# Other byte offsets for the gates' buffers, and an unread transposition ahead of three TensorE stages

### What does this kernel compute?

```python
proj = x @ w_in                      # 2048 -> [q | k | v | rnn_x | rnn_y | gate_logits]
y_attn = sliding_window_attention(q, k, v, sinks) @ w_attn_proj
rx = causal_dwconv(rx, rnn_conv_w, rnn_conv_b)
hr = rg_lru(rx, lru_wa, lru_ba, lru_wi, lru_bi, lru_lambda)   # two gates: 16 blocks of 160x160
y_rnn = (hr * gelu(ry)) @ w_rnn_proj                          # 2560 -> 2048
g_attn, g_rnn = split(sigmoid(gl + b_gate))
x = layer_norm(ALPHA * x + (g_attn * y_attn + g_rnn * y_rnn) @ w_out)
up = x @ ffn_w_up                                             # 2048 -> 6144
gate = causal_dwconv(x @ ffn_w_gate, ffn_conv_w, ffn_conv_b)
x = layer_norm(ALPHA * x + (gelu(gate) * up) @ ffn_w_down)
```

### What was edited?

The gates' weight buffers (lru_w and its low part in the same place, lru_w_hi) start 320 bytes later, and xc_lo 512 bytes later, to make room. A helper turns the identity matrix through TensorE into PSUM bank 6, where nothing reads it; it is called once ahead of the g_t panels, once ahead of the attention projection and once ahead of FFN half 1.

```diff
-        lru_w = at("lru_w", BIG + 61440, [P, 2, LRU_TILES * P])
-        lru_w_lo = at("lru_w_lo", BIG + 61440, [P, 2, LRU_TILES * P], F32R)
-        lru_w_hi = at("lru_w_hi", BIG + 74752, [P, 2, LRU_TILES * P], F32R)
+        lru_w = at("lru_w", BIG + 61760, [P, 2, LRU_TILES * P])
+        lru_w_lo = at("lru_w_lo", BIG + 61760, [P, 2, LRU_TILES * P], F32R)
+        lru_w_hi = at("lru_w_hi", BIG + 75072, [P, 2, LRU_TILES * P], F32R)
 
         xc_hi = at("xc_hi", BIG + 56320, [P, GRP, T], F32R)
-        xc_lo = at("xc_lo", BIG + 88064, [P, GRP, T], F32R)
+        xc_lo = at("xc_lo", BIG + 88576, [P, GRP, T], F32R)
...
+        def settle():
+            nc.tensor.transpose(bank[6][:, 0:P], ident, ident)
...
             pe.wait_ge(g_lo, 4)
+            settle()
             with pe.Fori(0, 2) as i:        # g_t panels
...
             pe.wait_ge(o_lo, NH // 2 + 1)
+            settle()
             with pe.Fori(0, 2) as i:        # attention projection
...
             for half in range(2):
+                if half:
+                    settle()
                 with pe.Fori(0, 6) as i:    # FFN half
```

### What does the profiler show before the change?

One profiled execution on the slowest core, in us unless ns is written; L12 is line 12 of the kernel. 1 busy time (PEld: TensorE's weight loads), 2 busy tenths in 40 slices (PEclk: granted clock), 3 DMA queues, 4 the chain that ended last, 5 costly groups with the idle time before them and its releaser, 6 DMA issues.

```text
span 1729.3 us, 32111 instructions
## 1 busy us (share of the span) xinstructions
PE 1696.2 (98%) x13020; PEld 1618.0 (94%) x13020; DVE 1026.0 (59%) x1190; ACT 844.4 (49%) x1027; POOL 31.4 (2%) x30
## 2 busy tenths in 40 slices
PE   7999999999999999999999999999999999999996
PEld 7999999999999999999888999998889999999885
DVE  5695695444446666655557666665544555655556
ACT  5567566444446666644336444444333444444332
POOL 0000000000000000000000000000000000000002
PEclk9999999999999999999999999999999999999998
DMA  9464453656544344455754655565555555555551
GB/s 305 139 214 157 150 190 123 209 197 211 185 151 167 123 169 141 152 190 177 289 193 148 194 194 194 192 240 192 192 191 186 193 185 180 193 183 183 194 194 73
DMA packets 157142, 317.15 MB, mean 183 GB/s; under 512 B 6008, under 2 KB 11800, under 8 KB 156312
## 3 DMA queue, kind: packets, MB, share of 16 engines
q1 hardware_dynamic: 157080, 316.28, 54.8%
HBM read 314.16 MB, written 2.10 MB: 183 GB/s over the span
## 4 chain that ended last, share of the span: by engine, by line
PE 93%; DVE 3%; ACT 2%; issue 1%; DMA 1%; SPq 0%; DVEq 0%; ACTq 0%
PE bank L268 68%; PE bank L295 20%; PE bank L484 2%; ACT s_buf L787 1%; PE bank L554 1%; PE bank L541 1%; PE bank L280 1%; DMA raw<-in_w_in_dram 1%; DVE s_buf L1028 1%; DVE smax L1032 1%; PE bank L532 0%; DVE res L1239 0%; DVE res L1235 0%; ACT w_hi L239 0%; PE bank L556 0%
## 5 line engine op out<-in xcount | busy, mean ns | idle before, releaser
L268 PE MATMUL bank<-act_t,w_hi 128*128 128x256 f32 x5952 | 1044.1, 280 | 8.0 <-DVE w_lo L246 8.0
L246 DVE TENSOR_TENSOR w_lo<-raw,w_hi 128x1024 fp32r<-128x1024 f32 (+1 forms) x552 | 694.2, 1271 | 595.5 <-ACT w_hi L239 595.4
L239 ACT ACTIVATE w_hi<-raw 128x1024 fp32r<-128x1024 f32 (+1 forms) x552 | 600.4, 1096 | 735.2 <-PE bank L268 532.3
L268 PEld LDWEIGHTS bank<-act_t,w_hi 128*128 128x128 f32 x5952 | 906.5, 189 | 12.3 <-issue 6.8
L268 PE MATMUL bank<-act_t,w_lo 128*128 128x256 f32 x2976 | 831.0, 279 | 0.0
L268 PEld LDWEIGHTS bank<-act_t,w_lo 128*128 128x128 f32 x2976 | 564.4, 190 | 0.0
L295 PE MATMUL bank<-w_hi,f_t 128*128 128x512 f32 x768 | 236.7, 389 | 0.0
L295 PEld LDWEIGHTS bank<-w_hi,f_t 128*128 128x128 f32 x768 | 144.1, 188 | 29.9
L295 PE MATMUL bank<-w_lo,f_t 128*128 128x512 f32 x384 | 149.4, 389 | 0.0
L268 PE MATMUL bank<-g_t,w_hi 128*128 128x256 f32 x640 | 108.9, 276 | 0.0
L268 PEld LDWEIGHTS bank<-g_t,w_hi 128*128 128x128 f32 x640 | 96.2, 188 | 0.0
(11 more groups left out here) (137 smaller groups left out, 940.8 us busy)
## 6 DMA issues: line engine op xcount, KB each, us to landing
raw<-in_w_in_dram SPq DMA_DIRECT2D x52, 1024.0 KB, 5.0
raw<-in_ffn_w_gate_dram SPq DMA_DIRECT2D x48, 1024.0 KB, 5.1
raw<-in_ffn_w_up_dram SPq DMA_DIRECT2D x48, 1024.0 KB, 5.1
raw<-in_ffn_w_down_dram SPq DMA_DIRECT2D x48, 1024.0 KB, 5.1
raw<-in_w_in_dram SPq DMA_DIRECT2D x32, 1280.0 KB, 6.1
raw<-in_w_rnn_proj_dram SPq DMA_DIRECT2D x16, 1280.0 KB, 6.0
raw<-in_w_attn_proj_dram SPq DMA_DIRECT2D x16, 1024.0 KB, 5.1
raw<-in_w_out_dram SPq DMA_DIRECT2D x16, 1024.0 KB, 5.1
```

Source lines behind the costliest of these rows:

```text
L239: nc.scalar.activation(w_hi[:, slot, 0:size], raw[:, chunk, half:half + size], ACT.Copy)\
L246: nc.vector.tensor_tensor(w_lo[:, slot, 0:size], raw[:, chunk, half:half + size], w_hi[:, slot, 0:size].bitcast(F32), ALU.subtract).then_i ...
L268: last = nc.tensor.matmul(dst, w[:, slot, at_ % size:at_ % size + P], moving[:, kt, part, :], start=(kt == 0 and n == 0 and c % 2 == 0), s ...
```

### How fast was the old version?

| what | value |
|---|---|
| time, median of 3 runs | 1729.28 us (1726.69 to 1739.9) |
| the profiled execution: time, span | 1731.06 us, 1729.3 us |
| TensorE matmuls busy | 1696.2 us, 98% of the span, 13020 instructions |
| TensorE weight loads busy | 1618.0 us, 94% |
| VectorE, ScalarE busy | 1026.0 us (59%), 844.4 us (49%) |
| L268 act_t with w_hi, 128x256, x5952 | mean 280 ns each |
| L268 g_t with w_hi, x640; o_t with w_hi, x512 | mean 276 ns; 281 ns |
| L484 gates, three groups of x104 | mean 283 ns |
| L615 transpositions of the normed rows, x32 | mean 276 ns |

### What happened to the run time?

Change in run time: -0.98%.

| | before | after |
|---|---|---|
| time, median of 11 runs | 1728.1 us (1725.89 to 1870.75) | 1717.01 us (1703.93 to 1725.96) |
| ratio | | 0.9902, 95% interval 0.9877 to 0.9926 |
| the profiled execution: time, span | 1731.06 us, 1729.3 us | 1706.05 us, 1704.3 us |
| TensorE matmuls busy | 1696.2 us | 1670.5 us |

The gain is about 1%. (The highest run of before was a disturbed one and is not in the ratio.) The times after do not cluster at their median: of the 11, four lie at 1704 to 1706 us, one at 1709, five at 1717 to 1719 and one at 1726. The other ten of before form two groups, eight at 1726 to 1730 us and two at 1740. The ratio is that of the means, 1713.2 and 1730.1 us, and stands for 16.9 us; the medians differ by 11.1. The profiled execution is one of the quickest, so its trace shows the change at its best.

What follows compares the result with a forecast made beforehand. TensorE was taken to bound the kernel. Second FFN half 10 us, attention projection 3.9 and recurrence with q 11.6 made 25 us; with the recurrence counted at 8, the forecast was 1707.5 us, range 1699 to 1727.

Steps and rivals of the forecast that it cites:

- Faster by over 1%: Outcome for the whole kernel, given chance 0.62, against 0.35 for within 1% and 0.03 for slower.
- TensorE sets the end, and its pace passes into the time: Whole kernel: TensorE is 93% of the chain that ended last, so its matmul pace passes straight into the time.
- Second FFN half, 10 us: Second FFN half: 2304 products, each 4.3 ns quicker after a transposition ahead, 10 us saved.
- Attention projection, 3.9 us: Attention projection: 768 products, each 5 ns quicker after a transposition ahead, 3.9 us saved.
- Gates: Recurrence gates: weights and moving operand lie alike modulo 512 bytes; 320 bytes apart gives the relation that the panels have.
- A pace, once there, holds: All TensorE stages: a pace, once set, sticks for hundreds of microseconds.
- recurrence and q together at 8 us: Recurrence and q panels: 11.6 us from 55 instead of 53 products per 6 us, counted as 8 for possible disturbances.
- The first FFN half as a stage that is always quick: First FFN half: runs at the fast pace, 112.4 ns per product, because it follows transpositions.
- the sum of 25 us: Whole kernel: saving if second FFN half, attention projection, recurrence and q all reach the fast pace.
- A transposition ahead should put it back: Stage starts: a transposition ahead restores the fast pace; three cost well under 1 us.
- the use as a guard: Ahead of the g_t panels: they are not slow now, so the transposition there only guards and gains nothing.
- a phase between weight loads and moving reads: TensorE: the pace is such a phase, which something sets and which then sticks; no size of its own.

### Why was the prediction right in its direction and too large in its size?

The main cause of the measured gain (1728.1 to 1717.01 us, ratio 0.9902) is the one transposition ahead of the second FFN half. That stage runs 2304 products of 256 columns; it took 271.4 us without an extra instruction ahead of it in both such traces and 261.2 us with the transposition in all eight. Alone, that transposition gave a ratio of 0.9942 (0.9914 to 0.9970), some 10 us; the full change's ratio, taken from the means of 1730.1 and 1713.2 us, stands for 17. An ordinary product in its place gave 261.1 us; nothing but a product of TensorE was tried there.

The prediction, 1707.5 us, had 1717.01 us inside its wide range of 1699 to 1727, but forecast a drop of 21.8 us where the medians differ by 11.1 and the means by 16.9. Faster by over 1%, to which it gave 0.62, is not shown: the interval, 0.9877 to 0.9926, lies on both sides of 0.99. Point by point:

- **TensorE sets the end, and its pace passes into the time: right.** In the first trace of the change, where the steady streams of all these stages were quick, the stages' gains of 7.6, 1.2, 3.5, 1.7 and 10.2 us add up to 24.2 of the 25.0 us by which the span fell.
- **Second FFN half, 10 us: right**, 10.2 us in every trace of the change. From start to start the two paces are 117.8 and 113.3 ns; counting in windows had given the prediction 4.3 ns for the difference.
- **Attention projection, 3.9 us: right.** It gave 3.5 us in all seven traces that had the transposition, and none in the four that had none or a plain product in its place. The prediction left out W_out, which runs behind it and gained 1.7 us each time the panel before it was quick, also behind the plain products where the panel was slow, so its cause is not settled.
- **Gates: right in kind.** The prediction blamed their weights and moving operand for lying alike modulo 512 bytes. With the weights shifted by 320 bytes against the moving operand a gate product took 276 ns instead of 283, and the pace behind the first gates stayed quick; with the same buffers moved by 512 bytes it took 283 ns and the pace fell, as before.
- **"A pace, once there, holds": the step that failed.** A wait can end it. At the quick pace TensorE runs ahead of VectorE and meets short waits for w_lo, about 0.3 us from start to start, in the fifth step of a recurrence panel; behind two of sixteen in the traces the stream went on slowly (in the change the recurrence then took 261.4 us, against 254.9 where it stayed quick), and the slow streams met no more such waits until q. The prediction counted recurrence and q together at 8 us; the three traces of the change gave 8.8, 5.6 and 11.9. Of this the q part, 1.2 to 3.0 us, is not shown to come from the offsets: in the trace with nothing but the last transposition, q gained 3.0 us too, because a longer wait turned its slow stream quick. With the new offsets and no transposition the recurrence took 262.7 us instead of 264.0 in the one trace, and the kernel's ratio was 0.9990 (0.9969 to 1.0010): by itself the shift changed the mean by nothing that the timing resolves, though four of those ten executions took 1721.7 to 1722.8 us, less than any of the kernel before beside them.
- **The first FFN half as a stage that is always quick: wrong.** The prediction took its quick pace from one trace. In one of three traces of the change it ran slowly, 273.0 us instead of 262, although the same 32 transpositions ran ahead of it, to which the prediction put down its quick pace. That execution took 1720.70 us where another took 1703.44; the slow first half and a wait that turned the recurrence slow make up 16.8 of the 17.2 us between their spans. The median lies between such executions, and the sum of 25 us stands for the quick ones. How often either happens was not measured, nor what makes the slower executions of the kernel before (two of ten at 1740 us).
- **"A transposition ahead should put it back": true at two places, not in general.** Behind the 512-column products of the down projection it was followed by the quick pace eight times in eight, behind the products of attention seven in seven. Between steps of a panel it was 8 in 16, and ahead of the g_t panels, behind the kv products, 5 in 7; those panels were quick in 2 of the 4 traces with none or with a plain product there, so the use as a guard that the prediction gave it is not shown. The transposition's own kind is not needed ahead of the second FFN half (a plain product there gave 261.1 us), but the plain product did nothing for the attention projection (90.5 us).

That two paces exist is shown, at an unchanged granted clock of 1.00; what in the engine makes them stays open. The prediction called it a phase between weight loads and moving reads; no run tested that.

### What carries over to other kernels?

Count how many products start per 30 us in each stage before trusting a mean: the same code ran at 257 and at 267 in one trace, with no wait and no change of clock to show for it. An odd instruction at the boundary of two stages can choose the better pace for a whole stage; put it where traces repeat its effect, and not into the middle of a stream that is already quick. When a gain rests on such a pace, look at several executions, because the profile may be of the best one.

### What did the runs show of the hardware that was not expected?

- A stream of 256-column float32r products has two steady spacings at the same granted clock of 1.00: about 113.3 ns (three in 0.34 us) and 117.8 ns (three in 0.353 us). In 2304 products the 4.5 ns between them make 10.2 us. The Trainium skill, "TensorE: Matmul & The Clock Gate", section "Back-to-back issue gap", gives 262 cycles for 256 columns at the full clock, as the gap of an isolated matmul, and says that in a stream of weight loads and matmuls both set the spacing; for 256 columns it gives no value of such a stream. The streams here fit that in lying above 262, at 272 and 283 cycles of 2.4 GHz; that there are two is not on the page.
- Where weights and moving operand lie relative to each other changes the product: with 320 bytes between the residues modulo 512 the gates' products took 276 ns (113.3 ns apart) in a quick stream and 281 ns (117.8 ns apart) in a slow one, with none 283 ns (120.0 ns apart). The Trainium skill, the same page, section "Step-by-step: what each phase is for", says that loading the next weights takes no SBUF read bandwidth from the running product. The gates' 120.0 ns do not sit well with that sentence; whether the loads are what collides was not measured.
- One 128x128 transposition can be followed by a lasting change of pace in either direction: ahead of the second FFN half by the quick pace for its 261 us, in the middle of a quick recurrence panel by the slow pace for 65 us, up to the next transposition.
